# Second MLP: up products by seven block products for eight in six of eight chunks

## What was changed

The second MLP takes the first one's way: `mixed_ff` replaces `feed_forward`, and the functions get the layer as an argument. Its token halves are 256 wide. Its sums of activations lie in the columns of `ah`, `al` and `hid` that held context tokens. In the second MLP the low part of one weight sum per pair (piece 4 of 7, "s3") is made by DVE, the others by POOL. One buffer of weight sums moves, and the loads and stores that prepare later tables change places in the queues. Hidden tiles are split by ACT (high) and DVE (low) there, as in the first MLP. Cut to its core:

```diff
     w_mix = [sb(f"w_mix{n}", [P, 512], at=e_at + 8192 + 2048 * n) for n in range(3)]
+    w_mix = [w_mix, w_mix[0:2] + [sb("w_mix_first", [P, 512], at=e_at)]]
...
+    def by_vector_low(layer, k):
+        return layer == 1 and k % 7 == 4
+    def pool_lows(e, layer, k):
+        done = sum(not by_vector_low(layer, i) for i in range(min(k, 13))) + FROM["piece_lo"]
+        return e.chunks(13, done) if layer == 0 else e.chunks(11, done + 12)
+    def token_halves(layer):
+        return (slice(0, 384), slice(384, TOK)) if layer == 0 else (slice(CTX, 512), slice(512, TOK))
...
-    def pair_banks(pair):
-        return (pa[:, 0:half], pa[:, 512:512 + half], pbk[:, 0:half]) if pair == 0 else \
+    def pair_banks(layer, pair):
+        half = (384, 256)[layer]
+        return (pa[:, 0:half], pa[:, 512:512 + half], pbk[:, 0:half]) if pair == 0 else \
             (pbk[:, 512:512 + half], acc[1][:, 0:half], acc[1][:, 512:512 + half])
...
+    def mixed_part(layer, n):
...
+        if n == 2:
+            return hid_full[0][:, :, 0:CTX], hid_hi[0][:, :, 0:CTX], hid_lo[0][:, :, 0:CTX]
+        k = slice(4 * n, 4 * n + 4)
+        return al_full[:, k, 0:CTX], ah[:, k, 0:CTX], al[:, k, 0:CTX]
...
# loads
-        load_ff(1, {"after the first chunk": prepare_loads, "after the last up": prepare_line})
+        load_mixed_ff(1, prepare_loads)
...
# ScalarE
-        high_ff()
+        high_ff(1, line_out, line_in)
...
# POOL: mixed_low(layer), low_ff(layer)
             for k in range(14):
+                if by_vector_low(layer, k):
+                    continue
...
-        split_only(e, 64 - 2 * SPLIT_SLOTS, low)
+        low_ff(1)
...
# VectorE
             def sums(pair):
...
+                if layer:
+                    dve.wait_ge(S["vector_lo"], e.chunks(2, pair - 12) + FROM["vector_lo"])
                 if pair:
-                    dve.wait_ge(S["piece_lo"], e.chunks(13, 5) + FROM["piece_lo"])
+                    dve.wait_ge(S["piece_lo"], pool_lows(e, layer, 5))
...
+            def low_of_sum(pair):
+                k = 7 * pair + 4
+                dve.wait_ge(S["piece_hi"], e.chunks(13, k + 1) + FROM["piece_hi"])
+                TT(piece_place(e, wlo, k), piece_source(layer, k), piece_place(e, whi, k).bitcast(F32),
+                   ALU.subtract).then_inc(S["vector_lo"], 1)
...
             def mixed(chunk, b):
                 take(0, b, 0)
+                if layer:
+                    low_of_sum(0)
                 take(0, b, 1)
                 sums(1)
                 take(0, b, 2)
...
                 take(1, b, 0)
+                if layer:
+                    low_of_sum(1)
                 take(1, b, 1)
...
-        mlp(1, 3, LATENT, {"before the last up": prepare_tables, "before the last down": prepare_bias},
-            tail=last_rows_of_second)
+        mixed_mlp(1, 3, LATENT, last_rows_of_second, prepare_tables, prepare_bias)
...
# TensorE
-                        if k < 13:
-                            pe.wait_ge(S["piece_lo"], e.chunks(13, k + 1) + FROM["piece_lo"])
+                        if by_vector_low(layer, k):
+                            pe.wait_ge(S["vector_lo"], e.chunks(2, pair + 1 - 12) + FROM["vector_lo"])
+                        elif k < 13:
+                            pe.wait_ge(S["piece_lo"], pool_lows(e, layer, k + 1))
...
-        mlp(LATENT, 32, lambda: split_head(3, 4, 6), lambda: split_tail(4, 4, (hid_hi[1], hid_lo[1])),
-            {"before the last up": prepare_tables, "before the last down": prepare_bias})
+        mixed_mlp(1, LATENT, lambda: split_head(3, 4, 6), lambda: split_tail(4, 4, (hid_hi[1], hid_lo[1])),
+                  prepare_tables, prepare_bias)
```

More of the change, by code:

```diff
@@ L213, in _build @@
         "mix_high": ("mod_copied", 5),
-        "mix_ready": ("cv_added", 6)
+        "mix_ready": ("cv_added", 6),
+        "vector_lo": ("v_ready", 2)
     }
@@ L505, in copies_of @@
         return (m + 1) // 4, m + 1 - (m + 1) // 4
[L507 to L536, removed]
     PAIR_ORDER = ("11", "s2", "s1", "12", "s3", "s4", "22")
@@ L590, in pair_banks, with live @@
+    def live(layer):
+        return slice(CTX if layer else 0, TOK)
+    def pair_banks(layer, pair):
+        half = (384, 256)[layer]
         return (pa[:, 0:half], pa[:, 512:512 + half], pbk[:, 0:half]) if pair == 0 else \
             (pbk[:, 512:512 + half], acc[1][:, 0:half], acc[1][:, 512:512 + half])
[L593 to L605, removed]
+    def mixed_operand(layer, which):
+        first, second = token_halves(layer)
+        plain = {"11": (slice(0, 4), first), "12": (slice(4, 8), first), "s4": (slice(4, 8), second),
+                 "s3": (slice(0, 4), second)}
+        if which in plain:
+            k, tokens = plain[which]
+            return ah[:, k, tokens], al[:, k, tokens]
+        return mixed_part(layer, ("s1", "s2", "22").index(which))[1:]
@@ new lines, in mixed_part @@
+    def mixed_part(layer, n):
+        first, second = token_halves(layer)
+        if n == 3:
+            return al_full[:, 0:4, second], ah[:, 0:4, second], al[:, 0:4, second]
+        if layer == 0:
+            return mix_full[n][:, :, :], mix_hi[n][:, :, :], mix_lo[n][:, :, :]
+        if n == 2:
+            return hid_full[0][:, :, 0:CTX], hid_hi[0][:, :, 0:CTX], hid_lo[0][:, :, 0:CTX]
+        k = slice(4 * n, 4 * n + 4)
+        return al_full[:, k, 0:CTX], ah[:, k, 0:CTX], al[:, k, 0:CTX]
@@ L1241, in _, with load_mixed_ff @@
         e.n["g"] = e.n["q"] = 3 * KT
[L1243 to L1251, removed]
+        def load_mixed_ff(layer, after_first=None):
+            up, down = A["w_ff1"][layer], A["w_ff2"][layer]
             def load_four(c, b):
@@ L1265, in load_down @@
                 else:
-                    e.eng.wait_ge(S["piece_lo"], e.chunks(13, (6, 7, 13)[j] - 13) + FROM["piece_lo"])
+                    e.eng.wait_ge(S["piece_lo"], pool_lows(e, layer, (6, 7, 13)[j]) - (13, 11)[layer])
                 e.eng.dma_start(raw[j][:, :].rearrange("p (k n) -> p k n", k=4),
@@ L1271, in load_up @@
             def load_up(c, j, b):
+                if after_first and (c, j) == (1, 0):
+                    after_first()
                 load_slot(e, up[:, c * 512 + j * P:c * 512 + j * P + P], KT)
@@ L1505, in _, with high_of_hidden, high_of_mixed, store_zeros @@
         split_norm_act(e, 1, 3, AFFINE[1], following=2)
-        def high_ff():
-            u0 = e.n["u"]
-            split_only(e, 8, high)
+        def high_of_hidden(layer, b, j, number):
+            act.wait_ge(S["squared"], number + FROM["squared"])
+            act.activation(hid_hi[b][:, j, live(layer)], hid_full[b][:, j, live(layer)], ACT.Copy
+                           ).then_inc(S["hid_high"], 1)
+        def high_of_mixed(layer, n):
+            full, high_part, _ = mixed_part(layer, n)
+            act.wait_ge(S["mixed"], n + 1 + 4 * layer + FROM["mixed"])
+            act.activation(high_part, full, ACT.Copy).then_inc(S["mix_high"], 1)
+        def store_zeros():
             act.wait_ge(S["zeros_made"], 1)
@@ L1512, in high_ff, with high_of_plain_chunks, piece_high @@
                           zero_rows[:, :].unsqueeze(1).to_broadcast([P, LIST, D])).then_inc(S["rows_zeroed"], 16)
[L1513 to L1539, removed]
+        def high_of_plain_chunks(layer):
+            for s in range(5, 12):
+                early()
+                if s < 10:
+                    high_of_hidden(layer, 0 if s == 5 else 1, 3 if s == 5 else s - 6, 29 * layer + s - 4)
+                if 6 <= s < 9:
+                    high_of_mixed(layer, s - 6)
+                if s == 11:
+                    high_of_mixed(layer, 3)
+                if s == 8 and layer == 1:
+                    store_zeros()
+        def piece_high(layer, k):
             pair, which = k // 7, PAIR_ORDER[k % 7]
@@ L1557, in keep_first, with keep_corner @@
                            ).then_inc(S["pair_act"], 1)
-        def keep_corner(pair, b):
+        def keep_corner(layer, pair, b):
             act.wait_ge(S["piece_done"], e.chunks(14, 7 * pair + 4) + FROM["piece_done"])
-            act.activation(hid_full[b][:, 2 * pair, 0:half], pair_banks(pair)[0], ACT.Copy
+            act.activation(hid_full[b][:, 2 * pair, token_halves(layer)[0]], pair_banks(layer, pair)[0], ACT.Copy
                            ).then_inc(S["pair_act"], 1)
-        def high_of_tile(b, n):
-            act.wait_ge(S["squared"], e.chunks(4, 5 + n + 1) + FROM["squared"])
-            act.activation(hid_hi[b][:, n, :], hid_full[b][:, n, :], ACT.Copy).then_inc(S["hid_high"], 1)
@@ L1570, in mixed_then_down, with high_of_tile @@
-        def mixed_then_down(b, last=4):
+        def mixed_then_down(layer, b, late=None):
+            def high_of_tile(n):
+                high_of_hidden(layer, b, n, e.chunks(4, 5 + 5 * layer + n + 1))
             for k in range(4):
-                piece_high(k)
-            keep_first(0, b)
+                piece_high(layer, k)
+            keep_first(layer, 0, b)
```

(145 more changed lines are left out.)

53 lines of the change are left out of this document (17 added, 36 removed).

## The program it belongs to

```python
def sq_relu_mlp(h, w1, w2):
    return jnp.square(jax.nn.relu(h @ w1)) @ w2     # w1: 1024 x 4096, w2: 4096 x 1024
...
xl = xl + mod_l[5][:, None, :] * sq_relu_mlp(hl, w_ff1[i], w_ff2[i])   # 512 latent tokens, both layers
xc = xc + mod_c[5] * sq_relu_mlp(hc, w_ff1[i], w_ff2[i])               # 256 context tokens, layer 0 alone
```

## The kernel as it stood

| What | Value |
|---|---|
| Time, median of 3 runs | 2255.76 us (2254.8 to 2258.33) |
| The profiled execution's own time | 2254.09 us |
| Its span in the trace | 2252.1 us |
| TensorE busy, share of the span | 2160.8 us, 96% |
| VectorE busy | 1395.8 us, 62% |
| ScalarE busy | 873.3 us, 39% |
| POOL busy | 726.2 us, 32% |
| TensorE's part of the chain that ended last | 86% |
| The share in it of the shared product helper on `acc` (L742) | 39% |
| First MLP's stretch, 470 to 830: TensorE / DVE / POOL busy | 359.6 / 201.0 / 177.2 of 360 us |
| Second MLP's stretch, 1215 to 1560: TensorE / DVE / POOL busy | 343.7 / 199.3 / 145.5 of 345 us |
| TensorE's granted clock in these two stretches | 1.00 and 0.99 |

### Its profile

The page is one execution under the profiler, slowest core; times in us unless marked ns, Lnnn a source line. Parts: engine busy times, 40 slices in busy tenths (PEclk is TensorE's granted clock), DMA queues, the critical chain, the costliest instruction groups (busy, mean ns, idle before and its releaser), DMA issues.

```text
span 2252.1 us, 31187 instructions
## 1 busy us (share of the span) xinstructions
PE 2160.8 (96%) x11698; PEld 1805.9 (80%) x11698; DVE 1395.8 (62%) x1868; ACT 873.3 (39%) x1318; POOL 726.2 (32%) x438
## 2 busy tenths in 40 slices
PE   6999999999999999988999999999998999899997
PEld 5777678999999998764558888888877888788885
DVE  5689845875555554545654665455337652799997
ACT  3322234232222233235644112112223534677775
POOL 0011015254444445213335444435342243111011
PEclk7999999999999999999999999999999999899999
DMA  9699942122221222200003563333231234699996
GB/s 322 200 271 279 270 160 75 48 61 64 63 75 56 75 76 66 68 29 5 6 25 87 174 241 99 95 112 99 75 94 47 66 89 178 226 398 404 405 405 249
DMA packets 254624, 328.65 MB, mean 146 GB/s; under 512 B 15022, under 2 KB 200879, under 8 KB 242231
## 3 DMA queue, kind: packets, MB, share of 16 engines
q1 hardware_dynamic: 242524, 291.67, 39.5%
q10 hardware_dynamic: 8395, 22.41, 2.5%
q0 software_dynamic: 3600, 13.11, 1.6%
HBM read 299.17 MB, written 27.98 MB: 145 GB/s over the span
## 4 chain that ended last, share of the span: by engine, by line
PE 86%; DVE 8%; DMA 3%; ACT 1%; issue 1%; POOL 1%; ACTq 0%; SPq 0%; DVEq 0%; POOLq 0%
PE acc L742 39%; PE acc L3567 8%; PE pb L3585 4%; PE acc L3026 3%; PE acc L3174 3%; PE pa L3174 3%; PE acc L3090 2%; PE pa L3301 2%; PE acc L3287 2%; PE pb L3174 2%; DMA mod_raw<-in_w_mod 2%; PE pb L3314 2%; PE pb L2968 2%; PE acc L798 2%; PE acc L780 2%; PE pa L2915 1%
## 5 line engine op out<-in xcount | busy, mean ns | idle before, releaser
L681 POOL TENSOR_TENSOR wlo<-raw,whi 128x1024 fp32r<-128x1024 f32 x154 | 375.6, 2440 | 746.5 <-ACT whi L670 712.4
L670 ACT ACTIVATE whi<-raw 128x1024 fp32r<-128x1024 f32 x164 | 172.8, 1058 | 594.7 <-PE acc L742 523.2
L742 PE MATMUL acc<-ah,whi 128*128 128x512 f32 (+1 forms) x872 | 295.4, 373 | 4.3 <-DVE sg L2511 2.6
L742 PE MATMUL acc<-al,whi 128*128 128x512 f32 (+1 forms) x872 | 290.4, 367 | 0.0
L742 PE MATMUL acc<-ah,wlo 128*128 128x512 f32 (+1 forms) x872 | 290.1, 367 | 0.0
L1174 DVE TENSOR_TENSOR expert_lo<-expert_pair,expert_hi 128x1024 fp32r<-128x1024 f32 x192 | 224.5, 1219 | 14.5 <-ACT expert_hi L1169 14.5
L2190 DVE SCALAR_TENSOR_TENSOR x<-acc,mod,x 128x512 f32<-128x512 f32 (+1 forms) x174 | 109.5, 657 | 195.0 <-PE acc L742 195.0
L1169 ACT ACTIVATE expert_hi<-expert_pair 128x1024 fp32r<-128x1024 f32 x192 | 201.4, 1059 | 63.5 <-PE acc L3567 40.0
L742 PE MATMUL acc<-hid_hi,whi 128*128 128x384 f32 (+1 forms) x696 | 209.9, 355 | 2.0 <-DVE x L2190 1.6
L742 PE MATMUL acc<-hid_lo,whi 128*128 128x384 f32 (+1 forms) x696 | 208.1, 352 | 0.0
L742 PE MATMUL acc<-hid_hi,wlo 128*128 128x384 f32 (+1 forms) x696 | 208.0, 352 | 0.0
(11 more groups left out here) (584 smaller groups left out, 4458.2 us busy)
## 6 DMA issues: line engine op xcount, KB each, us to landing
raw<-in_w_ff SPq DMA_DIRECT2D x128, 512.0 KB, 4.0
mod_raw<-in_w_mod SPq DMA_DIRECT2D x80, 512.0 KB, 7.7
expert_pair<-in_expert_w_gate SPq DMA_DIRECT2D x32, 1024.0 KB, 8.0
expert_pair<-in_expert_w_up SPq DMA_DIRECT2D x32, 1024.0 KB, 7.7
expert_pair<-in_expert_w_down SPq DMA_DIRECT2D x32, 1024.0 KB, 7.2
raw<-in_w_in SPq DMA_DIRECT2D x30, 512.0 KB, 3.9
raw<-in_conv_w_pw SPq DMA_DIRECT2D x24, 512.0 KB, 12.7
expert_rows_dram<-zero_rows ACTq DMA_DIRECT2D x1, 12288.0 KB, 39.1
```

Of the source, the lines that this page charges most:

```text
L670: e.eng.activation(whi[e.n["q"] % 2][:, :], raw[r][:, :], ACT.Copy).then_inc(S["hi_ready"], 1)
L681: e.eng.tensor_tensor(wlo[b][:, :], raw[e.n["g"] % RING][:, :], whi[b][:, :].bitcast(F32), ALU.subtract).then_inc(S["lo_ready"], 1)
L742: ins = e.eng.matmul(o, w, m, start=keys.index(key) == n, stop=len(keys) - 1 - keys[::-1].index(key) == n)
```

## Timing with the edit

New time over old: 1.0111, so slower.

The kernel with the change took 2281.66 us (median of four runs, 2278.19 to 2285.65) against 2256.82 us before (four runs): 24.8 us longer, a ratio of 1.0111 with a 95% interval of 1.0088 to 1.0135. The profiled execution is one of the two longer ones (2285.65 us).

What follows compares the result with a forecast made beforehand. The prediction took TensorE to bound the second MLP, its matmuls following without a wait. From 2255.8 us it took 9.6 for shorter products and added waits of 6.7 and 8.4: 2261.3 us, range 2250 to 2273.

Steps and rivals of the forecast that it cites:

- What the products give: Second MLP, up part of six chunks: 168 matmuls at 0.120 us replace 96 at 0.227, saving 9.6 us without waits.
- The wait ahead of the down products: Behind each chunk: POOL's first down weight split takes 4.0 us against two pieces' 2.9; TensorE waits 1.1, 6.7 in all.
- The wait ahead of the seventh piece: VectorE's four weight sums between taking third and fifth products delay TensorE 1.4 us per chunk, 8.4 us in all.
- The forecast's strongest case for a faster kernel: VectorE's four sums, undisturbed by POOL, take some 3 us for 5; that wait vanishes: 2252.9 us, faster by 0.13%.
- The step that failed: the sum: Whole kernel: 2255.8 us, less 9.6 for shorter products, plus waits of 6.7 and 8.4, gives 2261.3 us, slower.

## Review

### Why the prediction was right in direction and wrong in size

**The main cause.** The forecast was 2261.3 us (range 2250 to 2273), 5.5 us longer than before; measured were 2281.66, 24.8 longer. The products did get shorter, and what feeds them did not. A piece (128 x 512 weights, twelve matmuls) lasts 1.44 us on TensorE with 256 columns of tokens where the same piece lasts 2.08 us with 384 in the first MLP, which was made this way already, but splitting its weights in a high and a low part, and making the weight sums, takes the same work on ScalarE, POOL and VectorE. In the second MLP's stretch TensorE was idle for 28.1 us of 367.6 with the change, against 0.65 of 339.3 before it. With all the waits removed (at the cost of leaving out part of the weight splits and of the mixing) the same matmuls took 328.0 us: the waits and what they bring cost 39.6 us, and against the kernel before the shorter products give back 11.3 (0.65 of it idle time of the kernel before). These figures are of one profiled execution each; that of the kernel with the change was one of the longer ones, 2285.65 us.

**What the products give: right.** The forecast counted 0.120 us per matmul of 256 columns and 9.6 us for the six chunks whose up part is made by block products (the mixed chunks). Measured: 1.44 us per piece of twelve, and 11.3 us for the whole stretch.

**The wait ahead of the down products: right.** The forecast gave 1.1 us per chunk, 6.7 us, because POOL's 2.4 us split of the first down weights cannot start before the last but one piece of the up part does. Measured: 1.03 to 1.08 us of idle time, 6.3 us in six chunks. With that split cut to 16 columns these waits were gone and the kernel took 2274.3 us, 7.4 less than 2281.7 (the kernel before took 1.8 less in the runs beside it).

**The wait ahead of the seventh piece: right in place, a little small.** The forecast gave 1.4 us per chunk: VectorE makes four weight sums between two takes of finished products. Measured: 1.72 and 1.66 us in five chunks. The two takes with the sums between them lasted 5.95 us where the forecast had 5.7. It is POOL that makes the sums late. One takes 0.69 us alone and up to 1.67 us beside POOL, and with POOL's pieces cut to 16 columns, VectorE's list untouched, four were made in 2.9 us instead of 5.3 and the wait was gone in these five chunks (2273.9 us). Moving the take between the sums, with POOL as it was, bought nothing that can be measured in the kernel's time (2280.0 us): the wait had cost 1.9 us per chunk from start to start, and 1.6 came back, most of it ahead of the twelfth piece. The Trainium skill, SBUF — State Buffer, section "SBUF: two separate sides", says that an operation of VectorE with two SBUF inputs and one of GpSimd (POOL) that reads SBUF take a port pair by an exclusive lock, and that the loser waits for the whole instruction. The traces agree: 0.69 and 1.67 us for sums with both inputs in SBUF, 0.42 us beside POOL or not for the take that reads PSUM. The forecast's strongest case for a faster kernel was that the sums run undisturbed, in 3 us; that did not happen, as POOL splits pieces with hardly a pause in that part of the chunk.

**The step that failed: the sum.** It took TensorE to be held up by these two waits alone, 15.1 us together, and put everything else at nothing without a reason. The two came to 14.8 us (6.3 in six chunks and 8.5 in five, without the long wait of the first mixed chunk). The other 24.8 of the 39.6 us (the same figure as the difference of the medians only by chance) were not in the sum at all:

- The first mixed chunk: 7.2 us of idle time, 6.8 of it in one wait ahead of the seventh piece. The weight sums need two weight slots at once, early, and one of their loads took 22.8 us, because it was issued into the 12 MB store of zero rows. Before, the same store ran in the same part of the program; loads beside it took up to 16.0 us, and TensorE still had no wait over 0.2 us in the MLP, which used its weight slots one by one. With the store in twelve parts, the first issued only behind this place, that load took 4.0 us, the wait fell to 2.0 us and the kernel took 2276.8 us.
- The way in: 5.7 us of idle time in the first two chunks, which are still made plainly. VectorE mixes the activations (makes their sums) there, and its operations on 1024 elements took 1.2 us alone and up to 3.4 beside POOL. ScalarE's high parts of the weights queue behind their results (a wait of 5.2 us on ScalarE ahead of TensorE's wait of 2.0), and two of TensorE's four waits are for VectorE's adding of products to the stream. These waits were absent where most of the mixing was cut to 16 columns, with everything else removed too, and present in every run without that cut. The mixing cut alone was not run.
- The clock: four times TensorE ran at the lower level for 3.2 to 3.8 us behind a wait, which cost 6.4 us in all. It did so once on the way in, once behind the long wait of the first mixed chunk and in two of the five other mixed chunks, and not at all where all waits were away.
- Some 5 us are left. A wait costs more than its idle time: behind it the first step is longer (0.23 us for 0.12 in the second mixed chunk), and the last matmul ahead of it is not overlapped. That is some 0.26 us for each of 19 waits, an estimate from the starts around one of them (2.00 and 0.23 us from start to start around a wait of 1.72, where 0.12 is usual).

With the store in parts, the take moved between the sums and the down split cut, all together, 2264.0 us were reached, still 1.0036 times the time before.

### What to carry to other kernels

When a stage's matmuls get shorter, list what every other engine must do per matmul group and set it against the new length, not the old: a pipeline that just fits at 384 columns (in the first MLP, no slack ahead of the down product, 0.3 us ahead of the seventh piece) has waits of 1 to 2 us at 256. Before work is given to an engine that looks free by its busy share (VectorE 62%, POOL 32%), see whether it shares something with its neighbour: look for one operation with two durations. And a new schedule needs its data earlier, so the large transfers beside it, harmless until then, belong in the sum, as does the way into the new scheme.

### What was not expected of the hardware

TensorE's clock fell to the lower level behind waits of 1.72 us, in chunks with another wait of 1.03 us: behind the seventh piece's wait in the second and fourth mixed chunks (granted 0.64 and 0.62), not in the third, fifth and sixth. With the store moved it was the second and fourth again, while a wait of 2.04 us in the first was followed by no fall (granted 1.00). With the 1.0 us wait removed and the 1.7 us one left, it fell in none of these five, and with the 1.0 us wait left and the 1.7 us one removed (by the moved take, or by cutting POOL's pieces) in none either. It also fell behind a wait of 1.88 us on the way in (granted 0.60), the last of four waits there; in the run with the down split cut the same four waits were followed by no fall (granted 1.00). What decides stays open.
